# Expert stage of a hybrid encoder layer: 24 of 1,024 gathered row sets moved from the tile loop to between the last group's additions

### What is the reference?

```python
# one layer: norm, token mixers, norm, then product-key retrieval of single-neuron experts
def block(xt):                                    # per block of 128 tokens
    ...                                           # top-16 experts of each of 8 heads: eidx, softmax weights g
    u = jnp.take(expert_u, eidx, axis=0)          # 128 rows of 1024 for every token
    act = jax.nn.gelu(jnp.einsum("phkd,pd->phk", u, xt), approximate=False)
    vv = jnp.take(expert_v, eidx, axis=0)
    return jnp.einsum("phk,phkd->pd", g * act, vv)
```

### Which lines change?

The dealing of row sets is scaled by 1000/1024, so 1,000 sets (7.81 a tile) are finished in the loop. After the loop the other 24 are run four at a time, each four ahead of one of the last group's six additions.

```diff
+    TAIL = 24
     gone_by = []
     for n in range(NK):
         last = gone_by[-1] if n else 0
-        want = 8 * (n // GS * GS) + (12, 24, 28, 32)[n % GS]
+        want = (8 * (n // GS * GS) + (12, 24, 28, 32)[n % GS]) * (GATHERS - TAIL) // GATHERS
         gone_by.append(min(want, (last // SLOTS + 1) * SLOTS))
...
             split_v(NK - 1)
-            gathers(GATHERS)
+            first, more = at[0], GATHERS - at[0]
             for u in range(NR):
+                gathers(first + more * (u + 1) // NR)
                 take(GROUPS - 1, u)
             dve.wait_ge(used, GATHERS)
             dve.wait_ge(v_taken, NR * GROUPS)
```

### Where does the old version spend its time?

The page is one execution under the profiler, slowest core; times in us unless marked ns, Lnnn a source line. Parts: engine busy times, 40 slices in busy tenths (PEclk is TensorE's granted clock), DMA queues, the critical chain, the costliest instruction groups (busy, mean ns, idle before and its releaser), DMA issues. The chain is left out here.

```text
span 3463.2 us, 48933 instructions
## 1 busy us (share of the span) xinstructions
PE 3083.7 (89%) x17637; PEld 2704.9 (78%) x17637; DVE 2933.5 (85%) x6501; ACT 1039.1 (30%) x2134; POOL 1870.8 (54%) x1733
## 2 busy tenths in 40 slices
PE   8999999888889898379999999999999999999991
PEld 5478888755889898379888888888888888898880
DVE  5555567657499999799999999999999999999977
ACT  2122222131177777522222222222222212222210
POOL 0000000000099999677777777777777677777740
PEclk8999999989999999689999999999999999999995
DMA  5332231273324434699999999999999999999964
GB/s 210 126 49 50 50 89 51 66 264 114 122 58 104 92 74 98 169 361 385 390 373 374 378 386 396 378 374 364 393 392 393 372 372 372 396 388 384 368 245 158
DMA packets 430620, 881.21 MB, mean 254 GB/s; under 512 B 196214, under 2 KB 218102, under 8 KB 428970
## 3 DMA queue, kind: packets, MB, share of 16 engines
q0 software_dynamic: 153264, 555.98, 42.0%
q1 hardware_dynamic: 277114, 322.10, 29.0%
HBM read 810.17 MB, written 67.80 MB: 254 GB/s over the span
## 5 line engine op out<-in xcount | busy, mean ns | idle before, releaser
L1726 POOL DMA_INDIRECT arena<-in_expert_u,experts x512 | 704.7, 1376 | 252.2 <-issue 128.3
L1726 POOL DMA_INDIRECT arena<-in_expert_v,experts x512 | 686.8, 1341 | 266.3 <-DVE arena L1855 134.9
L1855 DVE SCALAR_TENSOR_TENSOR arena<-arena,wgt 128x1024 f32<-128x1024 f32 x508 | 650.8, 1281 | 26.9 <-DMA arena<-in_expert_v,experts 3.2
L1846 DVE CUSTOM_DVE_ANT_1 arena<-arena,h2T 128x1024 f32<-128x1024 f32 x512 | 608.7, 1217 | 23.9 <-DMA arena<-in_expert_u,experts 23.1
L1479 POOL TENSOR_SCALAR hotJ<-cst,pickT 128x128 f32<-128x128 f32 x640 | 441.6, 707 | 126.3 <-ACT pickT L1452 94.6
L1742 PE MATMUL a<-h2T_hi,uhi 128*128 128x320 f32 x2048 | 345.5, 311 | 56.6 <-DVE ulo L1861 56.5
L1764 PE MATMUL v<-vhi,whi 128*128 128x512 f32 x768 | 307.3, 400 | 74.7 <-DVE vlo L1869 69.3
L1742 PEld LDWEIGHTS a<-h2T_hi,uhi 128*128 128x128 f32 x2048 | 315.6, 189 | 63.2 <-DVE ulo L1861 58.3
L1742 PE MATMUL a<-h2T_lo,uhi 128*128 128x320 f32 x2048 | 344.5, 311 | 0.0
L1742 PE MATMUL a<-h2T_hi,ulo 128*128 128x320 f32 x2048 | 342.7, 309 | 0.0
L1742 PEld LDWEIGHTS a<-h2T_lo,uhi 128*128 128x128 f32 x2048 | 313.6, 189 | 0.0
(11 more groups left out here) (315 smaller groups left out, 5980.0 us busy)
## 6 DMA issues: line engine op xcount, KB each, us to landing
ub<-in_expert_uT SPq DMA_DIRECT2D x128, 512.0 KB, 7.1
arena<-in_expert_v SPq DMA_DIRECT2D x128, 512.0 KB, 8.1
weight_d<-arena SPq DMA_DIRECT2D x10, 4096.0 KB, 20.9
arena<-weight_d SPq DMA_DIRECT2D x128, 320.0 KB, 6.4
wa<-in_w_ada SPq DMA_DIRECT2D x8, 2048.0 KB
W<-in_w_heads SPq DMA_DIRECT2D x8, 2048.0 KB, 15.2
wa_o<-in_w_ada SPq DMA_DIRECT2D x4, 2048.0 KB
wq<-in_w_pq SPq DMA_DIRECT2D x4, 2048.0 KB, 19.7
```

The source lines that it names most:

```text
L1726: pool.indirect_dma_start(ring[:, r, :], None, table, bass.IndirectOffsetOnAxis(experts[:, gb, k % SLOTS:k % SLOTS + 1], 0)).then_inc(land ...
L1846: dve.tensor_tensor_reduce(u, u, h2, 1.0, 0.0, ALU.mult, ALU.add, dots[:, k:k + 1]).then_inc(used, 1)
L1855: dve.scalar_tensor_tensor(dst, src, wk, dst, ALU.mult, ALU.add).then_inc(used, 1)
```

### How long did it take before?

| what | value |
|---|---|
| three runs, us | 3458.88, 3464.50, 3468.43 |
| span of the profiled execution, us | 3463.2 (the three runs are timed executions; no other time is on hand for the profiled one) |
| VectorE busy in the span | 2933.5 us, 85% |
| TensorE busy in the span | 3083.7 us, 89% |
| four stores to `gath_d`, issue to landing, us | 2.6 to 5.6, median 5.3; the last one 2.6 |

### What was expected?

VectorE was taken to set the pace in the tile loop, with the DMA share as tight. 3464.5 us less 28 for the loop plus 13 for the end gave 3449.5; predicted 3449 us, range 3436 to 3464.

### Did it help?

Slower: a run takes 0.80% more time than it did.

The changed kernel takes 3488.5 us (median of four runs, 3485.0 to 3496.8) where the kernel before takes 3464.3 us: 24 us more, ratio 1.0080, 95% interval 1.0067 to 1.0093. The profiled execution took 3485.92 us, its span is 3482.8 us, 19.6 us above that of the kernel before. VectorE is busy 2934.1 us in all, against 2933.5 us: the work is the same, it only stands elsewhere. The profiled expert stage began some 5 us earlier than before, so the stage itself is longer by 25 us.

A forecast was written before the change was run, and what follows sets the result against it.

The forecast's parts named there:

- the loop's term: Tile loop: 24 additions at 1.33 us, 32 us off VectorE, give 22 to 32 us back, likeliest 28.
- The premise that VectorE's load sets the pace: Tile loop: VectorE, busy 195.39 of 200 us against TensorE's 192.51, sets the pace.
- The end: After the loop, under TensorE's last product: the moved sets, gathers and last store add together about 13 us.
- VectorE's 24 sets and six additions: At the end: VectorE takes 36 us in place of 28.5, so 7.5 us more.
- the 2 us allowed for it: At the end: GpSimd, with sixteen gathers left to issue, roughly keeps step and may add 2 us.
- The last store: At the end: the last store to gath_d, until now hidden, follows the last addition and adds about 4 us.
- The rival: Loop: TensorE's order or DMA fixes the period, nothing comes back, 3477 us; chance of slower by over 0.3%: 0.11.

### Why was the prediction wrong?

**Main cause.** A gain of 15 us was forecast, and the changed kernel took 24 us more (3488.5 against 3464.3, ratio 1.0080). Dealing 7.81 row sets a tile in place of 8 shifted the ends of the half blocks (128 sets each) off the ends of the groups of four tiles, and the rule that no tile runs past such an end then left tiles with 1 to 10 sets, followed by tiles with up to 20. In the profile the seven groups with these ends took 446.5 us, against 417.8 in the kernel before and 409.0 in a kernel with 24 sets left out evenly, so the ends cost 37 us there. With the uneven dealing alone, and nothing moved behind the loop, the kernel took 3493.0 us against 3451.7, ratio 1.0119: this alone turns the gain into a loss.

**How it costs.** VectorE works in program order. In a tile with one set it reached the additions of the product before TensorE had it and stood for 4.75 and 3.56 us; such waits rose from 1.7 to 40.8 us between 1600 and 3300 us, and are 9.6 us in the kernel with 24 sets left out evenly. What VectorE had not done there it did in the next tile, and TensorE stood up to 11.60 us for the operand that VectorE splits behind those sets. Late gathers were not the cause: VectorE's waits for gathered expert_u rows fell from 16.2 to 10.3 us. The cost grows with the shortfall: with the uneven dealing alone, groups with 9, 6 and 3 sets missing from the first tile took 6.4, 2.7 and 0.4 us longer than in the kernel before, with 11, 8, 5 and 2 missing from the second tile 15.4, 8.0, 3.8 and 0.7. Spreading the missing sets over later tiles took nearly all the added waits off TensorE and left the time the same (3480.6 against 3482.7 us on one chip): an idle microsecond of VectorE is lost where VectorE has no slack. The Trainium skill (Perfetto Trace Analysis, Optimization Strategy) advises to look for the gaps on the most contended engine and for what ends them; the trace agrees, the gap that counted was VectorE's 40.8 us, while the 11.60 us gap on TensorE could be moved without gain.

**The step that failed: the loop's term.** The prediction took 24 additions, 32 us or 1.0 us a group of four tiles, off VectorE, and expected 28 us of it back; the loop became 15.8 us longer (1882.0 us in place of 1866.2 between its first and last split of weights). It took the sets to leave evenly and never listed what the dealing rule yields tile by tile; the list shows the short tiles at once. But its size was off too. With 24 sets left out evenly the kernel took 3435.1 us against 3451.7, so 16.6 us come back (21 us by its trace), not 28. The premise that VectorE's load sets the pace was too strong: VectorE's busy time fell by 0.8 us a group, and groups in which expert_v rows are added fell from 60.0 to 59.4 us, those in which expert_u rows are multiplied only from 57.3 to 57.0. The last difference is small beside what executions differ by, since in three more kernels that deal these groups as before they took 57.2 to 57.7 us. The prediction read one busy share from a stretch that mixes both kinds; what else holds the expert_u groups was not separated.

**The end: right in kind, 13 us forecast, 9.0 measured.** The end runs from VectorE's last split of the expert_v operand to the first load of the final phase; it takes 39.45 us in place of 30.45. VectorE's 24 sets and six additions went as summed (3368.28 to 3404.13, 35.9 us, forecast 36), and its last addition ends 7.1 us later, forecast 7.5. GpSimd kept step, so the 2 us allowed for it were not needed. The last store cost 1.9 us where 4 were allowed: it waits for the last gathered set and not for the addition behind it, and the final phase began 2.5 us after that addition, in place of 0.55. With the 24 sets at the end left out, the changed kernel's loop alone stayed at ratio 1.0056, against 1.0080 and, timed again, 1.0070 with them: the end carries 5 to 8 us by these ratios, the loop the rest of the loss. So an even deal would have given, by estimate, 16.6 - 9 = 8 us of gain (12 us with the 21 of the trace), short of the 15 forecast.

**The rival: the right side, the wrong reason.** As the strongest way to the other side the prediction named that TensorE's order of work or the DMA fixes the loop's period, so that nothing comes back and the end's 13 us remain, 3477 us. The loop did not stay as it was: it became 15.8 us longer, and with 24 sets left out evenly it became 21 us shorter.

**The idea itself held, in small.** With the same 24 sets taken from the last 16 tiles, where nothing shifts a half block's end, the kernel took 3446.7 us against 3451.7, ratio 0.9988 (0.9978 to 0.9997); with 12 such sets, and the store under the product, 3445.7 against 3453.4, ratio 0.9977 (0.9965 to 0.9988).

### What carries over to other kernels?

When a schedule is dealt by a rule with rounding and stops, print what it deals tile by tile before and after the change: the sum may be right and single tiles empty. For an engine that works in program order and has little slack, keep each tile's load even against what it waits for, since idle time in a light tile does not come back. To move work into a hole at the end, take it from the stretch beside the hole, so that the alignment of the rest stays as it is.

### What did the runs show of the hardware?

A DMA share of 1.00 did not mean that the DMA set the pace. The kernel before shows 1.00 at 385 GB/s. With 24 sets of 512 KB fewer, dealt evenly, the groups of four tiles in which expert_u rows are multiplied, and which lost two thirds of a set each, took 57.0 us, against 57.2 to 57.7 in four kernels that deal them as before; two thirds of a set at 385 GB/s would be 0.9 us.

A stall costs TensorE more than its length. In the changed kernel TensorE worked without a gap from 2447.4 to 2461.4 us at a granted clock of 1.00 and then stood 11.60 us. Behind that, eight matmuls of 128x320 took 2.50 us, then 2.33 and 1.70, then 1.34 again, about 2.5 us lost to the two levels of the granted clock. Two stretches behind the stall, in which the granted clock (third number from the end) is 0.50, the lower level, and then 1.00:

```profile
2473.20:2476.80 3.60, 3.57 (x13) 3.57 (x14) 3.60 (x5) 0.00 (x0) 2.99 (x3) 0.50 1.01 387
...
2479.20:2490.00 10.80, 10.61 (x56) 9.08 (x55) 10.80 (x19) 1.64 (x3) 8.97 (x7) 1.00 1.02 395
```

The Trainium skill (TensorE: Matmul & The Clock Gate, Part 1: The HAM clock gate) puts the two levels at 1.2 and 2.4 GHz; the trace agrees in size, 2.50 / 1.34 is 1.9.

With 24 sets taken from the last 16 tiles, TensorE's waits for the low part of the expert_v operand in the last four groups fell from 10.2 to 1.9 us, and the granted clock was 1.00, against 0.97 before; first a row of that kernel:

```profile
3121.00:3345.00 224.00, 220.06 (x1228) 199.35 (x1226) 202.52 (x210) 56.06 (x81) 144.67 (x105) 1.00 0.92 336
```

and the same four groups of the kernel before:

```profile
3117.00:3356.00 239.00, 225.98 (x1223) 202.97 (x1221) 232.09 (x232) 56.34 (x81) 163.18 (x122) 0.97 0.95 358
```

The four groups came down by 15 us. VectorE is busy 202.52 of 224 us there and TensorE 220.06, so TensorE is now the fuller of the two. How much of the 15 us is the clock and how much the waits was not measured apart.
